# Encoder layer with a mixture of experts: second gate by column groups, weights behind the first gathers, another order in the last normalization

## The diff under test

Four things are done. (1) The second gate's row is formed in four column groups of one bank with 256 columns each, all of it before the lists are finished, and two short groups of warm-up matmuls stand where parts of it stood; the four turns for the scatter table go behind the first block's gate matmuls, into banks of their own. (2) The weights of the second expert, and all behind them in the queue, wait for the first gather, from the third transfer on for the second gather. (3) In the last stage ten tiles of `y` rows have buffers in place of four, and a semaphore counts one to three tiles together; ScalarE makes all its squares before it copies; SyncE issues the last stores. (4) Tiles 1, 3 and 5 get their last scale and bias on GpSimd, and tile 10 on VectorE in place of TensorE. Four semaphore pairs of the mixer become one pair.

```diff
-F_SLOTS = 4
+F_SLOTS = 10
+Y_GROUP = (0, 1, 2, 3, 3, 4, 4, 5, 5, 6, 6, 6)
-PE_TILES = (NT - 4, NT - 3, NT - 2)
+PE_TILES = (NT - 4, NT - 3)
+POOL_TILES = (1, 3, 5)
+        def turn_bank(n):
+            return {6: 1, 7: 5}.get(n, 4 + n % 2 * 2)
...
 # SyncE
             store_x1(NT - 1)
             sp.wait_ge(S["x1_stored"], 16 * (NT - 1))
-            for c in range(4):
-                load_gu(1, c)
+            sp.wait_ge(gathered[0], 16)
+            load_gu(1, 0)
+            load_gu(1, 1)
+            sp.wait_ge(gathered[1], 16)
+            load_gu(1, 2)
+            load_gu(1, 3)
             load_dn(1)
...
-                sp.dma_start(y0[s][:], y_d[bass.ds(t * P, P), :]).then_inc(y_loaded[s], 16)
-                sp.dma_start(y1[s][:], y_d[bass.ds(T + t * P, P), :]).then_inc(y_loaded[s], 16)
+                sp.dma_start(y0[s][:], y_d[bass.ds(t * P, P), :]).then_inc(y_loaded[Y_GROUP[t]], 16)
+                sp.dma_start(y1[s][:], y_d[bass.ds(T + t * P, P), :]).then_inc(y_loaded[Y_GROUP[t]], 16)
+            for t in range(NT - 2, NT):
+                q = 0 if t < SEQ_TILES[0][1] else 1
+                for b in range(2 if t == NT - 1 else 1):
+                    sp.wait_ge(S["f_ready"], t - len(PE_TILES + POOL_TILES) + 1 + b)
+                    c = slice(512 * b, 512 * (b + 1)) if t == NT - 1 else slice(0, D)
+                    sp.dma_start(y_out[q][bass.ds((t - SEQ_TILES[q][0]) * P, P), c], fin[t][:, c]).then_inc(S["f_stored"], 16)
...
 # GpSimd
             for t in range(NT):
+                if t - 1 in POOL_TILES:
+                    pool.wait_ge(S["f_gained"], t)
+                    pool.wait_ge(S["f_rstd_made"], t)
+                    st.done(nc.gpsimd.tensor_scalar(fin[t - 1][:], fin[t - 1][:], f_rstd[:, t - 1:t], None, ALU.mult))
+                    st.sync()
+                    nc.gpsimd.tensor_tensor(fin[t - 1][:], fin[t - 1][:], ln2_b[:], ALU.add).then_inc(S["f_pooled"], 1)
...
 # ScalarE
+            act.wait_ge(S["g2_made"], 1)
+            for g in range(NQ):
+                nc.scalar.activation(g2_rows[0:2, g * DQ:(g + 1) * DQ], ps[0][g * RB:g * RB + 2, 0:DQ], ACT.Copy).then_inc(S["g2_row"], 1)
             act.wait_ge(S["list_dve"], 3)
...
+            silu(0)
             table_out(table_s, 5, float(NQ))
-            silu(0)
             table_out(table_s, 7, float(NQ))
...
-                if t - 2 in PE_TILES:
-                    f_copy(t - 2)
-            f_copy(NT - 2)
-            for b in range(2):
-                act.wait_ge(S["f_ready"], NT - len(PE_TILES) + b)
-                f_store(NT - 1, 512 * b, 512 * (b + 1))
-            act.wait_ge(S["f_stored"], 16 * (NT + 1))
+            for t in PE_TILES:
+                f_copy(t)
...
 # VectorE: the five operations that make tab_r move from before to behind turn_x(0, 0, 1),
 # and table_out(table_s, 4, ...) into late_tables
...
-                if t >= 2 and t - 2 not in PE_TILES:
+                if t >= 2 and t - 2 not in PE_TILES + POOL_TILES:
                     f_scale(t - 2)
             dve.wait_ge(S["f_stats"], 2 * NT)
             nv.tensor_scalar(f_varr[:, NT - 1:NT], f_sqsum[:, NT - 1:NT], 1.0 / D, EPS, ALU.mult, ALU.add).then_inc(S["f_stats"], 1)
+            f_scale(NT - 2)
             f_gain(NT - 1)
...
 # TensorE
-                for n in range(n0, n1):
-                    b, k = n // KD, n % KD
-                    last = mm(ps[b][0:2, :], c_cols[:, k, :], g2_raw[b][:, k, :], start=k == 0, stop=k == KD - 1)
-                if n1 == 2 * KD:
+                for k in range(n0, n1):
+                    for g in range(NQ):
+                        last = mm(ps[0][g * RB:g * RB + 2, 0:DQ], c_cols[:, k, :], g2_raw[g // 2][:, k, g % 2 * DQ:(g % 2 + 1) * DQ], start=k == 0, stop=k == KD - 1)
+                if n1 == KD:
...
-            g2_part(8, 10)
+            warm(1, 6)
             pick(5)
...
-            g2_part(10, 13)
             turn(2)
             turn(3)
-            g2_part(13, 16)
-            pe.wait_ge(S["list_dve"], 6)
-            turn(4)
-            turn(5)
-            warm(3, 10)
+            warm(1, 6)
             pe.wait_ge(S["eid_ready"], 1)
...
             gate_up(0, 0, 1)
-            for n in (2 * NQ - 2, 2 * NQ - 1):
+            pe.wait_ge(S["list_dve"], 6)
+            for n in range(NQ, 2 * NQ):
                 turn(n)
...
-                pe.wait_ge(y_loaded[slot], 32 * (t // F_SLOTS + 1))
+                pe.wait_ge(y_loaded[Y_GROUP[t]], 32 * Y_GROUP.count(Y_GROUP[t]))
```

More of the change, by code:

```diff
@@ L332, in encoder @@
         r = Region(W0)
-        y0 = [r.take(f"y0_{s}", [P, D]) for s in range(F_SLOTS)]
-        y1 = [r.take(f"y1_{s}", [P, D]) for s in range(F_SLOTS)]
+        low = F_SLOTS // 2
+        y0 = [r.take(f"y0_{s}", [P, D]) for s in range(low)]
+        y1 = [r.take(f"y1_{s}", [P, D]) for s in range(low)]
         squares = r.take("squares", [P, D])
@@ L339, in encoder @@
         bias_l = r.take("bias_l", [1, D], F32R)
+        y0 += [r.take(f"y0_{s}", [P, D]) for s in range(low, F_SLOTS)]
+        y1 += [r.take(f"y1_{s}", [P, D]) for s in range(low, F_SLOTS)]
+        assert r.at <= W0 + 96 * KB
         r = Region(V0 + 4 * KB * N_EARLY)
@@ L384, in encoder @@
             "c_loaded rows_loaded small_loaded sp_rows_loaded wsp_loaded ident_made c_silu cT_made c_ready mod_init"
-            " colsT_made cols_ready wspT_made wspT_ready rowsum_made rowsum_ready off_made off_ready"
+            " colsT_made cols_ready spw_made spw_ready"
             " edge_iota spl_ones"
@@ L401, in encoder @@
             " idx_ready xe_made gu_done dn_done silu_made act_made ae_made gain_made y_ready y_idx"
-            " last_loaded y_summed f_taken f_stats f_rstd_made f_gained f_ready f_diag f_summed f_copied f_stored"
+            " last_loaded y_summed f_taken f_stats f_rstd_made f_gained f_ready f_diag f_pooled f_summed f_copied f_stored"
             " dve_steps pool_steps dve_carrier pool_carrier"
@@ L409, in encoder @@
         gu_loaded = [[sem(f"gu_loaded{s}_{c}") for c in range(3)] for s in range(RING)]
-        y_loaded = [sem(f"y_loaded{s}") for s in range(F_SLOTS)]
+        y_loaded = [sem(f"y_loaded{s}") for s in range(Y_GROUP[-1] + 1)]
         x1_loaded = sem("x1_loaded")
@@ L658, in _ @@
                     sp.wait_ge(S["y_summed"], 2 * (t - F_SLOTS + 1))
-                sp.dma_start(y0[s][:], y_d[bass.ds(t * P, P), :]).then_inc(y_loaded[s], 16)
-                sp.dma_start(y1[s][:], y_d[bass.ds(T + t * P, P), :]).then_inc(y_loaded[s], 16)
+                sp.dma_start(y0[s][:], y_d[bass.ds(t * P, P), :]).then_inc(y_loaded[Y_GROUP[t]], 16)
[6 more added lines that the diff above has]
+                    sp.dma_start(y_out[q][bass.ds((t - SEQ_TILES[q][0]) * P, P), c], fin[t][:, c]).then_inc(S["f_stored"], 16)
+            sp.wait_ge(S["f_stored"], 16 * (NT + 1))
         @block.gpsimd
@@ L898, in _ @@
             copy_p(0, 1)
[L899 to L902, removed]
+            act.wait_ge(S["spw_made"], 1)
+            nc.scalar.activation(w_spT[:], ps[4][:].rearrange("p (h q) -> p h q", h=HEADS), ACT.Copy).then_inc(S["spw_ready"], 1)
+            act.wait_ge(S["spw_made"], 2)
+            nc.scalar.activation(sp_r[0:1, :], ps[5][0:1, :], ACT.Copy, scale=-2.0).then_inc(S["spw_ready"], 1)
             for i in range(1, NP):
@@ L909, in _ @@
                 if i == 1:
-                    act.wait_ge(S["off_made"], 1)
-                    nc.scalar.activation(s_off[:], ps[4][:].rearrange("p (h q) -> p h q", h=HEADS), ACT.Copy).then_inc(S["off_ready"], 1)
+                    act.wait_ge(S["spw_made"], 3)
+                    nc.scalar.activation(s_off[:], ps[4][:].rearrange("p (h q) -> p h q", h=HEADS), ACT.Copy).then_inc(S["spw_ready"], 1)
                 gelu_u(i, 1)
@@ L982, in table_out @@
                 act.wait_ge(S["turned"], n + 2)
-                nc.scalar.activation(table_part(t, n % NQ), ps[6][:, 0:COLS], ACT.Identity, scale=at, bias=gcol[:, 0:1]).then_inc(S["w_act"], 1)
+                nc.scalar.activation(table_part(t, n % NQ), ps[turn_bank(n)][:, 0:COLS], ACT.Identity, scale=at, bias=gcol[:, 0:1]).then_inc(S["w_act"], 1)
             table_out(table_g, 1, -float(NQ))
@@ L990, in _ @@
             nc.scalar.activation(spare[:], half_neg[0:1, :], ACT.Silu)
-            act.wait_ge(S["g2_made"], 1)
-            for b in range(2):
-                nc.scalar.activation(g2_rows[0:2, b * AW:(b + 1) * AW], ps[b][0:2, :], ACT.Copy).then_inc(S["g2_row"], 1)
             def silu(i):
@@ L1030, in _, with f_store @@
             make_diag(N_DIAG, NT)
-            def f_store(t, lo=0, hi=D):
+            def f_store(t):
                 q = 0 if t < SEQ_TILES[0][1] else 1
-                nc.scalar.dma_start(y_out[q][bass.ds((t - SEQ_TILES[q][0]) * P, P), lo:hi], fin[t][:, lo:hi]).then_inc(S["f_stored"], 16)
+                nc.scalar.dma_start(y_out[q][bass.ds((t - SEQ_TILES[q][0]) * P, P), :], fin[t][:]).then_inc(S["f_stored"], 16)
             def f_copy(t):
```

(47 more changed lines are left out.)

## What the kernel has to compute

```python
mod = silu(c) @ w_ada + b_ada            # shift, scale, gate of two sub-layers
x = layer_norm(ALPHA*x + g1 * token_mixer(x*(1+sc1) + sh1), ln1_g, ln1_b)
h = x*(1+sc2) + sh2
# router: one of 4 groups, then 2 of its 8 experts for each token
# each expert e:  y = (silu(h W_gate[e]) * (h W_up[e])) W_down[e]
x = layer_norm(ALPHA*x + g2 * (w0*y0 + w1*y1), ln2_g, ln2_b)
```

## The kernel as it stood

| | before |
|---|---|
| median of 3 runs | 1148.65 us (1147.9 to 1149.03) |
| profiled execution, own time | 1152.29 us |
| profiled execution, span | 1150.5 us |
| busy PE / DVE / ACT / POOL | 98% / 50% / 16% / 32% |
| bytes moved by DMA | 319.40 MB, mean 278 GB/s over the span |
| PE share of the chain that ended last | 56% |

### Profiler output for the unedited kernel

How to read it: one execution, slowest core, us unless ns; L and a number is a source line. 1 busy time by engine, 2 the same in 40 slices (tenths; PEclk the granted TensorE clock), 3 DMA queues, 4 the chain that set the end, 5 groups by cost and what they waited for, 6 DMA issues and landing times.

```text
span 1150.5 us, 36942 instructions
## 1 busy us (share of the span) xinstructions
PE 1123.2 (98%) x15108; PEld 798.1 (69%) x15109; DVE 574.4 (50%) x1510; ACT 179.3 (16%) x386; POOL 364.7 (32%) x574
## 2 busy tenths in 40 slices
PE   8999999999999999899999999999999999999998
PEld 7889999998878876266666666666666666666743
DVE  3555355356899999733333333333333333333376
ACT  3331111113122221120000000000000000000334
POOL 0043321001000000044444454444444444444322
PEclk9999999999989999899999999999999999999999
DMA  9964231025422357989999778999979999299995
GB/s 302 327 186 148 81 106 38 19 71 155 159 110 111 111 183 273 388 342 411 412 373 414 317 276 323 413 416 412 409 289 413 410 414 413 83 411 415 355 376 241
DMA packets 105346, 319.40 MB, mean 278 GB/s; under 512 B 14475, under 2 KB 46363, under 8 KB 88902
## 3 DMA queue, kind: packets, MB, share of 16 engines
q1 hardware_dynamic: 90934, 287.04, 65.4%
q0 software_dynamic: 12480, 25.23, 6.0%
q10 hardware_dynamic: 1872, 6.29, 1.4%
HBM read 289.63 MB, written 33.61 MB: 281 GB/s over the span
## 4 chain that ended last, share of the span: by engine, by line
PE 56%; DMA 2%; DVE 2%; issue 1%; ACT 0%; SPq 0%; POOLq 0%; DVEq 0%; ACTq 0%
PE bank L1937 34%; PE bank L1947 17%; PE bank L1997 1%; PE bank L1998 1%; DMA y<-y_rows 1%; PE bank L1901 1%; PE bank L1847 1%; PE bank L2010 1%; DMA y_rows<-y_sb,s_idx 0%; DVE pick_v L1378 0%; PE bank L1574 0%; DVE h L1312 0%; PE bank L2004 0%; PE bank L2005 0%; DVE pick_in L1374 0%
## 5 line engine op out<-in xcount | busy, mean ns | idle before, releaser
L1937 PE MATMUL bank<-gu,xT 128*32 128x256 f32 x7168 | 408.1, 379 | 3.5 <-issue 3.5
L1937 PEld LDWEIGHTS bank<-gu,xT 128*32 128x32 f32 x7168 | 241.8, 110 | 150.6 <-issue 9.0
L1947 PE MATMUL bank<-dn,aT 128*32 128x256 f32 x3584 | 214.6, 379 | 1.5 <-DVE aT L1484 1.5
L1947 PEld LDWEIGHTS bank<-dn,aT 128*32 128x32 f32 x3584 | 121.7, 110 | 73.3 <-DVE aT L1484 1.9
L1476 DVE STREAM_TRANSPOSE xT<-xg 128x256 f32<-128x256 f32 x113 | 50.3, 445 | 237.2 <-PE bank L1937 237.2
L744 POOL DMA_INDIRECT xg<-h_rows,g_idx x116 | 131.2, 1131 | 118.2 <-POOL g_idx L741 95.6
L756 POOL DMA_INDIRECT y_rows<-y_sb,s_idx x112 | 114.5, 1022 | 112.6 <-POOL s_idx L752 98.8
L999 ACT ACTIVATE act_s<-bank 128x128 f32<-128x128 f32 x112 | 31.1, 278 | 552.0 <-PE bank L1937 552.0
L1591 PE MATMUL bank<-hT_h,win_h 128*128 128x256 f32 x384 | 110.0, 286 | 2.2 <-ACT z2T L867 1.1
L1592 PE MATMUL bank<-hT_l,win_h 128*128 128x256 f32 x384 | 107.2, 279 | 0.0
L1593 PE MATMUL bank<-hT_h,win_l 128*128 128x256 f32 x384 | 107.2, 279 | 0.0
(11 more groups left out here) (288 smaller groups left out, 1322.0 us busy)
## 6 DMA issues: line engine op xcount, KB each, us to landing
gu<-in_w_gate_up SPq DMA_DIRECT2D x128, 1024.0 KB, 13.4
dn<-in_w_down SPq DMA_DIRECT2D x64, 1024.0 KB
y<-y_rows SPq DMA_DIRECT2D x24, 512.0 KB, 6.9
ada_raw<-in_w_ada SPq DMA_DIRECT2D x20, 512.0 KB, 7.9
ada_raw<-in_w_ada SPq DMA_DIRECT2D x10, 1024.0 KB, 5.9
win_raw<-in_w_in SPq DMA_DIRECT2D x8, 768.0 KB, 9.1
h_rows<-h SPq DMA_DIRECT2D x12, 512.0 KB, 2.6
fin<-x_rows SPq DMA_DIRECT2D x12, 512.0 KB
```

Source lines behind the costliest of these rows:

```text
L1937: last = mm(ps[2][g * RB:(g + 1) * RB, 0:2 * HQ], xT[:, k * RB:(k + 1) * RB], cols[:, g], start=k == 0, stop=k == KD - 1)
L1947: last = mm(ps[3][g * RB:(g + 1) * RB, 0:DQ], aT[:, k * RB:(k + 1) * RB], dn[s][:, k, g * DQ:(g + 1) * DQ], start=k == 0, stop=k == KE - 1)
```

## Timing with the edit

Slower: a run takes 0.92% more time than it did.

The changed kernel takes 1161.38 us (median of 4 runs, 1160.71 to 1161.62), the kernel before 1148.84 us (4 runs): 12.5 us more by the medians. The ratio taken over all the runs is 1.0092, with a 95% interval of 1.0072 to 1.0112, which is 8 to 13 us. The profiled executions differ by less, 1159.9 against 1150.5 us of span, because the one of before was itself 3 us over its median (1152.29 us); what follows goes by these two traces. Executions of one kernel differ by some us (the kernel before ran from 1147.78 to 1153.53 us in 19 runs), so a difference of 1 or 2 us between two traces says little by itself.

The account below looks back on a forecast made before the run. It took expert weight transfers to limit the first stretch and PE the last normalization: 1148.65 + 1 (lists to experts) - 4.5 (last normalization) = about 1145.2 us, 1139.5 to 1150 in 8 of 10.

Parts of the forecast that it names:

- the slack: Sixth expert's gate weights: complete at 555.5 by bytes counted in order, needed shortly after 560.47, so about 8 us to spare.
- The start: Router's lists to first expert block: gather lands at 483.2, first block starts about 485, 8 us sooner.
- The price in transfers: DMA engines resting about 469 to 485 and before the second gather cost 11 us of transfer; stretch ends 1 us later.
- The last stage: Last normalization: PE at 3.44 us a tile becomes the limit, last residual 1.5 us sooner, last store issued 4.5 us sooner.
- The end: After the last residual: squares no longer behind another tile's copy, over 3 us; one PE tile fewer before the last stores.
- The other side: Gathers land later than taken, experts stall 7 us or more, last three tiles eat 2 us: 1153 us; slower 0.11.

## Looking back

### Why the prediction was wrong

The prediction was 1145.2 us (1139.5 to 1150), faster by 3.5 us; measured was 1161.38 us, slower by 12.5 us (8 to 13 by the interval). Two steps failed. Between the router's lists and the sixth expert, the slack that the weights were thought to have was too large, and the clock that a stall costs stood at nothing. In the last normalization, the work given to GpSimd was taken as free, and the waits for semaphores shared by several tiles were left out of the sum. Between the two traces the kernel lost 8.1 us ahead of the last stage, where 1 us was forecast, and 1.3 us in it, where a gain of 4.5 was forecast; the other 3 us to the 12.5 are what the traced execution of before took over its median.

**Main cause.** The weights of the second expert, and all behind them, wait for the first gathers. With these two waits alone put into the kernel before, the time rose from 1149.59 to 1159.33 us; with them alone taken out of the changed kernel it fell from 1161.38 to 1151.66 us. The DMA engines rest at 2 and 7 GB/s from 472 to 482 us, and the weights come later ever after, until TensorE waits 7.5 us for them at the fifth and sixth experts. So the two waits cost about 9.7 us. GpSimd's tiles in the last stage cost about 3.5 us more: without the two waits the changed kernel took 1151.66 us, without them and without GpSimd's tiles 1148.13. What is then left of the change is 1.5 us faster than the kernel before (1149.59).

**The start: right for the first gate, not for what it is worth.** The prediction said that the first gate would start 8 us sooner, since the gather would no longer land late between weight transfers, and since turns and warm-ups would no longer stand ahead of the gate; it started 7.3 us sooner (485.51 against 492.83). The gather was the lesser reason. In the kernel before it was issued at 479.13 and, by the trace's completion records, landed at about 485.5; its block was transposed only at 488.91 and the gate began at 492.83, so other work ended last there. With the weights not held, and all else as changed, the first gate still started at 487.03. And of the 7.3 us only 3.4 were left at the third block (500.83 against 504.22): ahead of the second block stood 2.76 us of turns where it was 1.47, VectorE let it wait 1.2 us, and it ran for 5.35 us in place of 3.66, at a granted clock of 0.81 and 0.84.

**The price in transfers, right; the slack, mis-sized.** The prediction said that the pause would cost 11 us of transfer, against 8 us of slack at the sixth expert. The completion records of the two traces have the last of that expert's gate transfers at about 557.4 us before and 569.8 in the changed kernel, 12.4 us later. (Bytes summed over the stretches, GB/s times length from 467 us on, give 11.7 us, an estimate.) The kernel before needed the second half of these weights at about 563.7 (its first block of that expert starts at 561.95, half a block is 1.73 us), so the slack was about 6.3 us, not 8. The prediction had taken it from a completion at 555.5 that only counted bytes in order. The half block started at 569.83, 6.1 us later than before.

**The clock after the wait, missed.** TensorE stood idle for 3.0 and 4.5 us, and in the stretches with these stalls and behind them its granted clock was lower: 0.82 from 548 to 556 us, 0.89 and 0.90 from 564 to 580, where it was 1.00 before, so part of them ran at 1.2 GHz in place of 2.4. The 32 matmuls after the second wait took 3.31 us where half a block takes 1.73. With that, and some slower matmuls behind them, 6.1 becomes 7.9 us, at the next block and at the sixth expert's end (604.59 against 596.73). The prediction had put this stretch at 1 us later, with no term for the clock.

**The last stage, wrong.** The forecast was 4.5 us sooner, measured from the first `y` load to the end it was 1.3 us later (63.1 against 61.8). The step that failed here: "PE needs 3.44 us a tile for the sums and becomes the limit, so the last residual comes about 1.5 us sooner". Counted from the first `y` load the last residual came 5.1 us later (52.8 against 47.7). GpSimd's work had been taken as free. It relieved VectorE of three scales, 3 x 1.28 = 3.8 us; but the gains beside it grew from 15.3 to 19.6 us in all, and VectorE waited 2.4 us for `f_rstd` values that stood in line behind GpSimd's long operations (5.2 to 7.1 us for a tile). 4.3 + 2.4 - 3.8 is 2.9, and without GpSimd's tiles the last residual came 2.8 us sooner. The other 2.3 us remain without them, beside a wait of TensorE for `y` of 3.1 us, where it was 0.5. In the changed kernel the longer of these waits stand at the fourth and the tenth tile (1.4 and 0.9 us), the first of a pair and of the three that share a semaphore. By the completion records, taken in the order of issue, the fourth tile's own rows had landed at about 1110.5 us and those of its partner at 1113.70; TensorE went on at 1113.74. For the tenth tile it was 1128.2, the last of the three 1135.48, and TensorE at 1135.53. So the sharing caused both, as far as these records tell; separate semaphores were not tried, and why the rest of the 2.3 us came stays open.

**The end, right.** The last squares no longer stand behind a tile's copy: from the last residual to the end it took 10.3 us in place of 14.2, a gain of 3.8 us where about 3 was forecast (4.5 less the 1.5 at the last residual). The gain is there, but 5.1 us ahead of it outweigh it.

**The other side**, named in the prediction as 1153 us by a stall of 7 us or more and 2 us at the last three tiles, was nearer to what came, but not by its own condition. It asked for gathers that land later than taken. The first landed 3.1 us after its issue, not 4.1, and 0.9 us later than the 483.2 taken only because it was issued 1.9 us later than before; that is too little for the 7.5 us of stalls. Of its 2 us at the last three tiles 0.9 came. It had nothing for GpSimd, and its time counted the gain at the end in full.

### What to carry to other kernels

A pause in a stream of transfers that later runs full is a debt: it is paid at the first place where the slack of the ring is smaller than the pause, here 80 us on, and the stall costs some clock besides. So before a bulk transfer is held back for a small urgent one, work out the bytes still to come and the time of need at the tightest consumer, not at the next one. And work moved to an idle engine is not free: price what it shares with the engine it relieves, and what small result stands in line behind it.

### What the runs showed of the hardware that had not been expected

VectorE and GpSimd stopped each other. In the changed kernel GpSimd's addition ran from 1128.42 to 1130.77 us; the gain that VectorE began at 1128.81 ended at 1131.85, 1.08 us after the addition, little less than the 1.28 us that it takes by itself. Where the gain was first (1118.09, 1.28 us), the addition of 1118.26 took 3.32 us in place of 2.35. The residual, which has one of its inputs in PSUM, took its 0.68 us beside GpSimd's operations too. The Trainium skill, page "SBUF — State Buffer", section "Who interferes with whom", has this rule: a VectorE instruction with two SBUF inputs contends with a GpSimd instruction that reads SBUF, for a shared port pair that one of them locks, and the order of issue decides which is blocked. This trace agrees for the addition, with 3.04 us for 1.28. It does not agree in full for GpSimd's multiplication, which reads SBUF as well: beside one (1125.49 us, 2.85 us) a gain begun at 1126.03 took only 1.64 us, and with GpSimd's order swapped a gain of 1119.87 us took its 1.28 us within a multiplication that ran from 1118.76 for 2.86 us. Recorded spans are rough for GpSimd. The Trainium skill, page "GPSIMD Engine Reference", section 3.1 "Elementwise — side-by-side cycle accounting", puts an addition of two tensors at about twice VectorE's time; here GpSimd's addition of 128x1024 took 2.35 us where it came first, and VectorE's gain of the same size 1.28 us: a ratio of 1.8.

TensorE had a lower clock ahead of the lists, where fewer and shorter matmuls of the second gate now stand between the last mixer steps. The granted clock from 455 to 467 us was 0.50 in the changed kernel, where it was 0.76 and then 1.00 before; the last router matmuls took 3.63 us in place of 1.97, and the lists, and with them the first gather, came 1.9 us later (481.05 against 479.13). With the old second gate and the weights held the clock there was 0.76 and 1.00 again, with the new one and no hold 0.50 and 0.50. So the lower clock came not with the held weights but with the moved second gate and its neighbours, or with the joined semaphores of the mixer; which of them did it was not tried. In the kernel before the clock fell later, to 0.50 from 477 to 482 us, where the changed kernel had 1.00.

The first gather (an indirect DMA of GpSimd) landed 3.0 us after its issue with the weights held, at 2 GB/s from 477 to 482 us, and 6.0 to 6.4 us after it with the weights not held and the DMA engines full, at 416 to 419 GB/s, by the completion records of the traces.
